# Softmax normalisation in a two-layer hybrid decoder: division on VectorE in place of logarithm and exponential on ScalarE

### Which function is being tuned?

```
logits = where(mask, q @ k.T * scale, -inf)
out_a  = rms_norm(softmax(logits) @ v)                      # group A, 4 heads of 64
a      = softmax(q1 @ k1.T) - lam * softmax(q2 @ k2.T)      # group D, 4 heads, two maps of width 32
out_d  = rms_norm(a @ v) * (1 - lam_init)
y = concat(out_a, out_b, out_c, out_d) @ w_out;  x = x + rms_norm(y)
# then a gated FFN with a causal convolution of width 3, and a gate on a per-layer embedding
```

### What does the change do?

The output banks are no longer copied. VectorE takes the reciprocal of the 64 rows of sums straight from the PSUM bank and multiplies the 64 rows of values, also straight from the bank; in group D the second map's product includes lambda, and the two maps are then added. The steps F1 (ScalarE's logarithm and exponential) and F2 are gone, and MIXER_ORDER is a new table of 856 steps instead of 904, with the same S, V, projection and convolution steps in another order.

```diff
-        def act_recip(e, l, u):
-            e.wait_ge(*ocpd.at(l, *u, 1))
...
-            if u[0] == "a":
-                for m in range(2):
-                    e.activation(out=lnd[own_rows(m), 0, :], in_=ocp[sum_rows(m), m, :], func=AF.Ln).then_inc(*(fin.tick(l, *u, "ln") if m else fin.tick(l, *u, "first")))
-                both = lnd[:, 0, :]
-            else:
-                e.activation(out=lnd[own_rows(u[3])], in_=ocp[sum_rows(u[3])], func=AF.Ln).then_inc(*fin.tick(l, *u, "ln"))
...
-            e.activation(out=both, in_=both, func=AF.Exp, scale=-1.0).then_inc(*fin.tick(l, *u, "exp"))
-        def dve_ocopy(e, l, u):
-            e.wait_ge(*pvm.at(l, *last_step(u)))
...
-            for m in range(2):
-                e.tensor_copy(out=ocp[:, m, :], in_=PS.of("O", l, *u, m)).then_inc(*ocpd.tick(l, *u, m))
         def dve_unit_out(e, l, u):
             g, c, qt, hh = u
-            e.wait_ge(*fin.at(l, *u, "exp"))
-            if g == "a":
...
-                e.tensor_tensor(out=ocp[hs], in0=ocp[hs], in1=lnd[hs], op=ALU.mult).then_inc(*ofin.tick(l, *u, "scaled"))
+            e.wait_ge(*pvm.at(l, *last_step(u)))
+            if unit_before(u) is None and l > 0:
+                x_gone(e, l, 3)
+            if unit_before(u):
+                e.wait_ge(*unit_done(l, unit_before(u)))
+            for m in range(2):
+                h = m if g == "a" else hh
+                bank, r = PS.of("O", l, *u, m), own_rows(h)
+                e.reciprocal(out=lnd[r, m, :], in_=bank[sum_rows(h), :]).then_inc(*fin.tick(l, *u, m))
+                e.wait_ge(*fin.at(l, *u, m))
+                if g == "a":
+                    e.tensor_tensor(out=catT[r, c, sl(qt)], in0=bank[r, :], in1=lnd[r, m, :], op=ALU.mult).then_inc(*ocpd.tick(l, *u, m))
+                elif m == 0:
+                    e.tensor_tensor(out=ocp[r, m, :], in0=bank[r, :], in1=lnd[r, m, :], op=ALU.mult).then_inc(*ocpd.tick(l, *u, m))
+                else:
+                    e.wait_ge(*lamd.at(l, "gs"))
+                    e.scalar_tensor_tensor(out=ocp[r, m, :], in0=bank[r, :], scalar=lt[r, 5:6], in1=lnd[r, m, :], op0=ALU.mult, op1=ALU.mult).then_inc(*ocpd.tick(l, *u, m))
+            if g == "d":
+                e.wait_ge(*ocpd.at(l, *u, 1))
...
+                e.tensor_tensor(out=ods[qt % 2][hs, :], in0=ocp[hs, 0, :], in1=ocp[hs, 1, :], op=ALU.add).then_inc(*ofin.tick(l, *u))
```

More of the change, by code:

```diff
@@ L28 @@
 MIXER_ORDER = """
[L29 to L44, removed]
@@ L45 @@
-S nsc V l4c V V S S S pc V S pw l5 V S S pw2 V S V S V V E S F2 V V pc nsc nqc V F1
+S gm0 S mm p0 S proj V pc nqb S S mm rot V S V V E gt0 S p0 proj p0 S gm0 diag proj V diag S pc V nqb S rot p0 proj V nqb nsb S gt0 nqb V v0 vp S nob
+S V V V rot rot S V E S v0 vp S v0 diag pc vp diag V ld diag nob S diag V diag diag V nsb S v0 S vp nob S nsb pc V V V nsb V nob S S V pc p0 S V
+S proj E S pc V V pc V S p0 proj S S p0 rot S V V rot qm S proj V V S ld S qm ld V p0 S V V S S proj V S V V S S V V rot S V rot S pc V V S E V
@@ new lines @@
+S qm dc dc S dc qm V S E S qm dc pc V S V V nqd0 S dc qm dc S dc V S dc S E V V S V p0 proj p0 rot S V proj V pc S S V rot p0 proj S S V nsd0 V V rot
+S ld V S V p0 E pc proj v0 S vp v0 vp V S rot S S V km pc V V V V S v0 S pc V S E S V nqd0 S vp v0 S V vp V pc p0 S proj S S V rot V nsd0 S nod0 V
+S nod0 V p0 V S V S V proj p0 S V proj S rot S V E pc V p0 S proj S dc S qm V ld S rot dc ld V V V S dc pc rot V S qm dc S dc dc S S V dc V V gm1 V S
+S V V V dc S S dc gt1 S dc E S V V V S V gm1 S V V nsd0 dc dc S dc S S V V gt1 pc dc pc S S dc S dc V V V S V V S E dc S V S S V V diag
@@ new lines @@
+S nqd0 dc dc dc V S pc S dc pc V V V S S V dc V S S dc dc nod0 S V S V S V S V S V S pc V S V S nqd0 V E V S p0 V S proj p0 rot S E
+S proj V V V diag V S S p0 S rot proj V pc V V rot nqa S nqa p0 S V proj V S V pc nsd0 nod0 S v0 vp V S V rot S nsa diag S S pc E v0 vp V V V S v0
+S vp v0 S V diag V pc S vp S noa ld V diag E V V S S nsa V S V S p0 V S proj V S S pc p0 proj V rot V S nqa ld p0 noa V diag S S rot proj qm V
+S pc diag V S nsa p0 pc S V S V V proj qm S V S V diag rot S V qm noa S V E V S rot V V pc qm S V S ld S V V S pc S V V S dc S dc S dc E
@@ new lines @@
+S pc qm V nsa qm V dc nqa V V S pc dc S dc V V nqd1 dc S V E S dc S V V S S nsd1 dc V S E V V S l0 dc dc S lq dc l1 V noa S S V l2 dc V S V S V S l3 S
+S qm nqd1 V V V qm E dc dc l4 S S S V V V S V lq nod1 dc V l4b S S nsd1 dc V S l5 pc V S l0 dc l4c V S V nod1 l1 S l2 E dc V V dc S lq V dc S dc
+S l3 pw V S nqc l4 l5 S dc V pw2 V dc S l4b V S dc V pc S l0 V l4c V S noc S V nsc dc S V l1 V S S S l2 V dc pc nqd1 S pw V S E dc dc nqc V pw2 S
+S V V S l4 dc V lq S V S l5 l4b V l3 nsc V S dc noc S nsd1 dc pc l4c V S S pc V l0 V S l1 S V l2 V S V V S nod1 l3 pw V pc l4 S S V l4b E S pw2 S V
@@ L46 @@
+S V S V l4c V noc V S V S pc S nsc S V S pc V V nqc V pw S pw2 S V V S l5 nqc V S V nsc V V E
 """
@@ L389, in build @@
         pgate, pemb, ystat, xstat = [sig(n) for n in ("pe_pgate", "pe_pemb", "pe_ystat", "pe_xstat")]
-        xnsq, nrs, zcp, qbc, ex, fin = [sig(n) for n in ("act_xnsq", "act_nrs", "act_zcp", "act_qbias", "act_exp", "act_fin")]
+        xnsq, nrs, zcp, qbc, ex = [sig(n) for n in ("act_xnsq", "act_nrs", "act_zcp", "act_qbias", "act_exp")]
         tabs, lame, gel, tnh, ln2, lsg = [sig(n) for n in ("act_sin", "act_lam", "act_gelu", "act_tanh", "act_ln2", "act_lsig")]
@@ L397, in build @@
         nout, rtab, qk1, qk2, vcp, kmean, gate, bst = [sig(n) for n in ("dve_nout", "dve_rtab", "dve_qk1", "dve_qk2", "dve_vcp", "dve_kmean", "dve_gate", "dve_bst")]
-        ocpd, ofin, lamd, qms, wsm, bnst, vln, smx, vone, lnb = [sig(n) for n in ("dve_ocp", "dve_ofin", "dve_lam", "dve_qm", "dve_ws", "dve_bn", "dve_vln", "dve_smix", "dve_vone", "dve_lnbias")]
+        fin, ocpd, ofin, lamd, qms, wsm, bnst, vln, smx, vone, lnb = [sig(n) for n in ("dve_recip", "dve_ocp", "dve_ofin", "dve_lam", "dve_qm", "dve_ws", "dve_bn", "dve_vln", "dve_smix", "dve_vone", "dve_lnbias")]
         dia, glu, cyc, cst, lz, pwc = [sig(n) for n in ("dve_diag", "dve_glu", "dve_conv", "dve_cstat", "dve_lz", "dve_pw")]
@@ L478, in mixer_order @@
             row = {"S": [("S",) + st for st in ATT], "V": [("V",) + st for st in ATT]}
-            for kind in ("E", "F1", "F2"):
+            for kind in ("E",):
                 row[kind] = [(kind,) + u for u in UNITS]
@@ L620, in n_ready @@
             if kind == "a":
-                return ofin.at(l, "a", c, t, 0)
+                return ocpd.at(l, "a", c, t, 0, 1)
             if kind == "b":
@@ L658, in unit_before, with unit_done @@
             return None if n == 0 else UNITS[n - 1]
+        def unit_done(l, u):
+            return ocpd.at(l, *u, 1) if u[0] == "a" else ofin.at(l, *u)
         def v_and_ones(g, s, h):
@@ L1126, in act_exp @@
             e.activation(out=p_slot(st)[:, :, c0:512], in_=PS.of("s", l, *st)[:, :, c0:512], func=AF.Exp, scale=0.125 if st[0] == "a" else DSCALE).then_inc(*ex.tick(l, *st))
-        def act_recip(e, l, u):
-            e.wait_ge(*ocpd.at(l, *u, 1))
-            if unit_before(u):
-                e.wait_ge(*ofin.at(l, *unit_before(u)))
-            if u[0] == "a":
-                for m in range(2):
-                    e.activation(out=lnd[own_rows(m), 0, :], in_=ocp[sum_rows(m), m, :], func=AF.Ln).then_inc(*(fin.tick(l, *u, "ln") if m else fin.tick(l, *u, "first")))
-                both = lnd[:, 0, :]
-            else:
-                e.activation(out=lnd[own_rows(u[3])], in_=ocp[sum_rows(u[3])], func=AF.Ln).then_inc(*fin.tick(l, *u, "ln"))
-                both = lnd[own_rows(u[3])]
-            e.wait_ge(*fin.at(l, *u, "ln"))
-            e.activation(out=both, in_=both, func=AF.Exp, scale=-1.0).then_inc(*fin.tick(l, *u, "exp"))
         def act_token(e, l, tok):
@@ L1163, in act_token @@
                 act_exp(e, l, a)
-            if kind == "F1":
-                act_recip(e, l, a)
             if kind == "gv":
@@ L1465, in dve_qmask @@
                 e.tensor_scalar(out=Qm[:, qt % 2, g, :], in0=Qd[:, qt, :], scalar1=GMASK[:, g:g + 1], scalar2=None, op0=ALU.mult).then_inc(*qms.tick(l, c, qt, g))
-        def dve_ocopy(e, l, u):
-            e.wait_ge(*pvm.at(l, *last_step(u)))
[L1469 to L1472, removed]
-            for m in range(2):
-                e.tensor_copy(out=ocp[:, m, :], in_=PS.of("O", l, *u, m)).then_inc(*ocpd.tick(l, *u, m))
         def dve_unit_out(e, l, u):
             g, c, qt, hh = u
-            e.wait_ge(*fin.at(l, *u, "exp"))
-            if g == "a":
[L1480 to L1484, removed]
-                e.tensor_tensor(out=ocp[hs], in0=ocp[hs], in1=lnd[hs], op=ALU.mult).then_inc(*ofin.tick(l, *u, "scaled"))
-                e.wait_ge(*ofin.at(l, *u, "scaled"))
+            e.wait_ge(*pvm.at(l, *last_step(u)))
[17 more added lines that the diff above has]
+                e.wait_ge(*ocpd.at(l, *u, 1))
                 if qt >= 2:
@@ L1490, in dve_unit_out @@
```

(6 more changed lines are left out.)

### Where does the old version spend its time?

The page is one execution under the profiler, slowest core; times in us unless marked ns, Lnnn a source line. Parts: engine busy times, 40 slices in busy tenths (PEclk is TensorE's granted clock), DMA queues, the critical chain, the costliest instruction groups (busy, mean ns, idle before and its releaser), DMA issues.

```text
span 2269.3 us, 40628 instructions; the slowest of 8 cores (2255.8 to 2269.3 us)
## 1 busy us (share of the span) xinstructions
PE 2112.6 (93%) x11344; PEld 991.3 (44%) x11344; DVE 1404.5 (62%) x2121; ACT 1418.7 (63%) x2238; POOL 968.3 (43%) x979
## 2 busy tenths in 40 slices
PE   5999999989999999999889999989899999999998
PEld 2544545434344344444345554544344434444443
DVE  5675636655867837475676763565468586474746
ACT  5757788986645637273454878889767373463623
POOL 4452513436645507162616433234377173351622
PEclk9999999999999999999999999999999999999999
DMA  8527455621464354443543357473214645444326
GB/s 203 123 36 103 73 73 107 96 90 49 140 179 141 128 178 140 145 143 111 156 143 62 59 89 98 70 131 81 88 54 141 180 135 165 148 138 149 130 88 197
DMA packets 68674, 270.12 MB, mean 119 GB/s; under 512 B 8336, under 2 KB 10128, under 8 KB 64816
## 3 DMA queue, kind: packets, MB, share of 16 engines
q1 hardware_dynamic: 55456, 210.30, 28.6%
q0 software_dynamic: 13008, 57.22, 17.3%
HBM read 305.83 MB, written 57.67 MB: 160 GB/s over the span
## 4 chain that ended last, share of the span: by engine, by line
PE 60%; issue 10%; POOL 9%; DVE 8%; ACT 6%; DMA 5%; SPq 0%; DVEq 0%; POOLq 0%; ACTq 0%
PE psp L1033 13%; PE psp L1043 11%; PE psp L844 6%; PE psp L863 6%; PE psp L1022 4%; PE psp L781 4%; PE psp L913 4%; POOL yt L1807 4%; POOL fT L1820 3%; PE psp L766 3%; PE psp L1054 2%; DVE tap L1641 2%; PE psp L803 2%; DMA wdns<-wdn_s 2%; DMA xst<-xT 1%
## 5 line engine op out<-in xcount | busy, mean ns | idle before, releaser
L1033 PE MATMUL psp<-hT_sb,wups 128*128 128x512 bf16 x2816 | 627.7, 379 | 21.4 <-DVE tap L1643 14.9
L1126 ACT ACTIVATE P<-psp 128x1024 bf16<-128x1024 f32 x480 | 413.3, 891 | 93.7 <-PE psp L846 47.5
L1033 PEld LDWEIGHTS psp<-hT_sb,wups 128*128 128x128 bf16 x2816 | 270.3, 98 | 363.3 <-issue 48.5
L1043 PE MATMUL psp<-fT,wdns 128*128 128x512 bf16 x1408 | 314.5, 379 | 8.7 <-DMA wdns<-wdn_s 5.1
L1641 DVE SCALAR_TENSOR_TENSOR tap<-psp,pv_sb,tap 128x511 f32<-128x511 f32 x352 | 262.5, 746 | 78.2 <-ACT tap L1341 66.4
L1341 ACT ACTIVATE tap<-psp,pv_sb 128x512 f32<-128x512 f32 x352 | 268.7, 774 | 36.6 <-PE psp L1033 34.2
L1643 DVE SCALAR_TENSOR_TENSOR tap<-psp,pv_sb,tap 128x510 f32<-128x510 f32 x352 | 263.5, 749 | 38.4 <-DVE tap L1641 2.3
L1267 ACT ACTIVATE sq<-psp 128x512 bf16<-128x512 f32 x128 | 76.3, 596 | 289.7 <-PE psp L1043 254.5
L1820 POOL TENSOR_TENSOR fT<-tap 128x512 bf16<-128x512 f32 x176 | 226.0, 1286 | 54.2 <-ACT tap L1346 51.4
L1633 DVE TENSOR_SCALAR yt<-psp,pv_sb 128x512 f32<-128x512 f32 x96 | 72.0, 750 | 273.8 <-ACT sq L1267 273.8
L1807 POOL TENSOR_TENSOR yt<-yt,rsY 128x512 f32<-128x512 f32 x128 | 170.1, 1334 | 116.3 <-ACT rsY L1272 116.3
(11 more groups left out here) (187 smaller groups left out, 3099.0 us busy)
## 6 DMA issues: line engine op xcount, KB each, us to landing
wups<-wup_s SPq DMA_DIRECT2D x176, 512.0 KB, 3.3
wdns<-wdn_s SPq DMA_DIRECT2D x64, 704.0 KB, 4.6
wup_s<-w_up POOLq DMA_DIRECT2D x44, 512.0 KB, 13.6
wgs<-wgt_s SPq DMA_DIRECT2D x32, 512.0 KB, 5.0
wdn_s<-w_down POOLq DMA_DIRECT2D x16, 704.0 KB, 11.9
ws<-w_in POOLq DMA_DIRECT2D x40, 256.0 KB, 6.9
xst<-xT SPq DMA_DIRECT2D x16, 512.0 KB, 12.4
x<-xT SPq DMA_DIRECT2D x4, 2048.0 KB, 7.8
```

The costliest lines, as they stand in the source:

```text
L1033: i = e.matmul(pair[:, gi, :], lhsT=wups[n % 3][:, kc, gi, :], rhs=hT[:, kc, sl(t)], start=kc == 0, stop=kc == 7)
L1043: i = e.matmul(bank, lhsT=wdns[n % 2][:, j, :], rhs=fT[:, j, :], start=j == 0, stop=j == NJ - 1)
L1126: e.activation(out=p_slot(st)[:, :, c0:512], in_=PS.of("s", l, *st)[:, :, c0:512], func=AF.Exp, scale=0.125 if st[0] == "a" else DSCALE).t ...
```

### How long did it take before?

| | |
|---|---|
| time, median of 3 runs | 2269.53 us (2269.18 to 2278.13) |
| the profiled execution | 2270.82 us, its span on the slowest core 2269.3 us |
| TensorE matmul busy | 2112.6 us, 93% of the span |
| VectorE busy | 1404.5 us, 62% |
| ScalarE busy | 1418.7 us, 63% |
| GpSimd busy | 968.3 us, 43% |
| copies of the output banks (VectorE, line 1474) | 96, 61.6 us busy |
| logarithms of group A and D (ScalarE, lines 1134 and 1137) | 32 at 0.63 us, 32 at 1.06 us |
| exponentials of the logarithms (ScalarE, line 1140) | 48, of 0.63 to 1.06 us |
| granted TensorE clock | 0.994 of full speed |

### What was expected?

TensorE was taken to set the pace in the attention stretches. About 110 us of stall over 48 units, less 20 us returned from ScalarE, was put at plus 85 us: 2355 us, range 2255 to 2470 us.

### What happened to the run time?

The edit cost 13.9% of the run time.

The changed kernel takes 2585.86 us (2581.32 to 2587.13), the kernel before 2270.36 us beside it: a ratio of 1.1387, 95% interval 1.1361 to 1.1413, or 315 us more.

A forecast was written before the change was run, and what follows sets the result against it.

The forecast's parts named there:

- A division takes several passes: Reciprocals in VectorE's tail of each unit: several passes taken as more likely than streaming at 0.65 us, about 3.4 us each.
- The second bank is held for about 8.2 us: In a unit's tail, reciprocal, product, reciprocal, product on VectorE keep the second output bank from TensorE for about 8.2 us.
- Gaps of near 6 us between units hide most of it: Between units, the new table's gaps near 6 us leave 2 to 3 us stall in 48 units, about 110 us.
- The bank hold as the place of the loss: Between attention units: TensorE stalls for held output banks, about 110 us, with evictions of projections queued behind.
- Nothing for the clock: TensorE's matmuls: the forecast had no term for a lower clock; it cited attention stretches at full clock before the change.
- Twenty microseconds back from ScalarE: Attention: about 98 us less ScalarE work returns at most waits for exponentials, 10 to 20 us; 20 us was subtracted.
- VectorE's share of the attention stretches rises to over 80%: Attention stretches: 96 reciprocals add some 260 us net to VectorE, raising its busy share from about 58% to over 80%.

### Why was the prediction wrong?

The direction was right and the size was not: 2355 us was forecast, plus 85 us; it became 2585.86 us, plus 315 us.

- *A division takes several passes, assumed 3.4 us for 512 elements.* The price held: 3.355 us. No row of the trace before gave it, so that it came so close was luck. The reciprocals are the main cause of the outcome: with copies in place of the 96 of them, all else as changed, the kernel took 2274.9 us beside 2273.8 us for the kernel before. The Trainium skill, page "VectorE: DVE Perf Modes", section "First, the fixed hardware budget", has the reciprocal as an iterative divide with a repeat count of 8; the trace shows no passes, but a duration of 4.9 times a copy of the same shape, which agrees in direction.
- *The second bank is held for about 8.2 us.* Held: 8.4 us on average, from the first reciprocal's start to the end of the second product.
- *Gaps of near 6 us between units hide most of it, which leaves two to three microseconds of stall in each of 48 units, about 110 us.* This is the step that failed first, and its term for the gap is what was mis-sized. TensorE's work between the last value matmul of a unit and the first of the next was 3.9 us on average in the changed kernel; with 0.5 us of other idle time it reached that matmul after 4.4 us. VectorE began a tail 0.6 us after the last value matmul, so 0.6 and 8.4 less 4.4 leaves 4.6 us, near what was measured: TensorE waited 206.2 us for the banks where it had waited 8.0 us, or 4.5 us at each of the 46 places between two units of a layer. With one reciprocal per unit the hold was 5.75 us and the wait 100.3 us, with copies 3.1 us and 10.0 us. VectorE's wait for a unit's last value matmul is not what grew: 71.8 us in 24 waits, and 62.1 us in 22 before the change. One reciprocal per unit cost 151 us in all, the second 160 us, against 128 us of work each.
- *The bank hold as the place of the loss.* True of this kernel's rows, but not the whole of it. With the banks copied out first the wait for them was 6.4 us, and the time still 2568.5 us: projections, values, statistics and the unit's own result were late instead. VectorE works in strict order, and what stands behind a tail is late whether or not the banks are free. That kernel also gave VectorE 62 us more work, mostly the copies, so how much of the loss is the hold's own stays open; an estimate from the price of tail work puts it at up to some 90 us.
- *Nothing for the clock.* This term was put at nothing without a reason, and it is 111 us: TensorE's busy time for the same matmuls went from 2112.6 to 2223.3 us. In the stretch from 460 to 560 us, in the mixer, the granted clock was 0.70 of 2.4 GHz and TensorE busy 74% of the time; before the change it was 0.98 in that stretch and TensorE 91% busy. With the reciprocals gone it was back at 0.99 over the whole kernel, and the busy time at 2116.1 us. The Trainium skill, page "TensorE: Matmul & The Clock Gate", section "What's actually happening", says that a gate halves the array's clock by how busy TensorE has been; the rows agree in kind.
- *Twenty microseconds back from ScalarE.* None came. The waits for exponentials, 19.5 us before, were 20.0 us after the change and 22.3 us with copies for reciprocals. ScalarE's logarithms and exponentials had run beside the matmuls at no cost that shows.
- *VectorE's share of the attention stretches rises to over 80%.* It didn't: from 60 to 620 us of the span VectorE was busy 64% of the time, and 61% before. Its work grew nearly as forecast (245 us, against 260 us), but the stretches grew with it. A share that stays low was no sign of slack here.

So the difference is 198 us more of waiting for the banks (110 us forecast), 111 us of slower matmuls (nothing forecast) and 6 us of other waiting (20 us less forecast). With 298 short reciprocals spread over VectorE's steps, results that nothing waited for, and copies in the tails, VectorE had 233 us more to do than with the copies alone and the kernel took 126 us longer, some 40% of the loss, in one execution. The rest goes with the work's lying in the tail, ahead of the next evictions and of the unit's own result. How much of the 111 us would remain if only the waits were filled with other work was not tried.

### What carries over to other kernels?

Before work is moved from an engine that runs beside the bottleneck to one that the bottleneck waits for, price the new instruction in that engine's serial order, not by its busy share: VectorE was only 64% busy, and each microsecond of reciprocal in a tail still cost 1.2 us. Measure the work that is to hide it, too: between two units TensorE had 3.9 us to do, not the 6 us that the forecast took, and 2.9 us in the trace of the old order, which was at hand. When one wait is named by the trace, ask what stands next in the same queue; copying the banks out first moved 200 us of waits to other tiles. Where the bottleneck is TensorE, add the clock to the bill of any stall: here it was a third of the loss.

### What did the runs show of the hardware?

The reciprocal on VectorE took 3.355 us for 64 x 512 from PSUM, 3.348 us from SBUF, 1.732 us for 64 x 256 and 0.941 us for 128 x 128. On 64 partitions that is 6.3 ns for each further column (1.62 us for 256), while a whole copy of 512 from PSUM took 0.69 us. Carried on to 128 columns it gives 0.92 us, and the reciprocal of 128 columns on 128 partitions took 0.94 us: twice the partitions cost next to nothing more.
